# Two-layer attention and expert trunk: exit norms from running sums, value weights loaded ahead of the sums, and a new order of the first attention's chunks

## What was changed

The closing layer norms no longer use the statistics instruction. The addition of the sums also gives each row's sum, ScalarE squares the deviations and sums them, GpSimd takes the power, and VectorE does the centring and the scaling in both layers (before, in layer 1, ScalarE scaled and GpSimd shifted). The first value weights are loaded ahead of the sums and split by ScalarE and VectorE during the last expert. TensorE turns the last hidden tile between the halves of the product before it, and transposes the next normed tile inside a value unit. In the first attention, head 0's decay sums come ahead of the last two value units, outputs alternate with chunk states, and ScalarE copies them out. The lines left out declare buffers and semaphores, and move the slots of a path for experts with over 128 rows.

```diff
                     n = n0 + m
                     if n == 1:
                         sp.wait_ge(par_loaded, 16 * 7)
-                    if n == fox0:
+                    if n == fox0 + 1:
                         load_sums(0)
...
-                    if L == 0 and t < 2:
-                        for q in (2 * t, 2 * t + 1):
-                            pool.wait_ge(w_high, CHUNKS * fox0 + q + 1)
-                            w, high, low = split_chunk(fox0, q)
-                            pool.tensor_tensor(low, w, high.bitcast(F32), ALU.subtract).then_inc(w_low, 1)
+                    pool.wait_ge(row_var, T * L + t + 1)
+                    pool.tensor_scalar(ln_r[:, t, 0:1], ln_mv[:, t, 1:2], LN_EPS, None, ALU.add).then_inc(ln_stats, 1)
                     inverse_deviation(2 * L + 1, t)
-                    if L == DEPTH - 1 and t:
-                        shift(t - 1)
-                if L == DEPTH - 1:
-                    shift(T - 1)
...
                 u0, src, _, _ = tails[L]
                 for s in range(T):
+                    if s == T - 1:
+                        pe.wait_ge(o_ev, 4 * H_A)
                     unit(u0 + s, frees=1 if s == T - 1 else 0)
...
-                def down(e):
-
-                    for h in range(2):
+                def down(e, halves=(0, 1)):
+
+                    for h in halves:
...
@@ -854,15 +848,17 @@
                         if e >= 1:
                             pe.wait_ge(hid_done, E * L + e)
                         wide(ps[:, 3, :], xgT[:, e % 2, :, :], "up", e)
-                    if e == E - 1:
-                        pe.wait_ge(ht_ev, E * L + e)
-                        pe.wait_ge(hid_done, E * L + e + 1)
-                        turn_hidden(hid).then_inc(ht_done, 1)
                     if e >= 1:
                         pe.wait_ge(ht_ev, E * L + e)
                         if 2 <= e < E:
                             pe.wait_ge(y_ev, 2 * (E * L + e - 1))
-                        down(e - 1)
+                        if e == E - 1:
+                            down(e - 1, (0,))
+                            pe.wait_ge(hid_done, E * L + e + 1)
+                            turn_hidden(hid).then_inc(ht_done, 1)
+                            down(e - 1, (1,))
+                        else:
+                            down(e - 1)
                     if e < E - 1:
                         pe.wait_ge(hid_done, E * L + e + 1)
                         turn_hidden(hid).then_inc(ht_done, 1)
...
-            for u in range(2 * H_A, U_GLA_TAIL):
-                unit(u, frees=1 if u % T == T - 1 else 0)
...
-            for s in (ev_act, ev_dve):
-                pe.wait_ge(s, sum(1 for x_ in units[:U_GLA_TAIL] if x_[3] == ("act" if s is ev_act else "dve")))
-            decay_sums(0)
+            def chunk_states(h, t):
+                if t == 0:
+                    if h == 0:
+                        pe.wait_ge(*taken(U_GLA_TAIL - 2))
+                        pe.wait_ge(*taken(U_GLA_TAIL - 1))
+                    else:
+                        pe.wait_ge(st_done, 7 * h - 1)
+                    pe.wait_ge(kt_ev, h + 1)
+                elif t == 1:
+                    pe.wait_ge(att_ev, h + 1)
+                else:
+                    pe.wait_ge(st_done, 7 * h + 2 * t - 2)
+                for c in range(CPT if t < T - 1 else 1):
+
+                    mm = pe.matmul(ps[:, KV_BANKS[t % 2] + c, 0:DV],
+                                   k_tok[c * CH:(c + 1) * CH, t, :],
+                                   mix[c * CH:(c + 1) * CH, t, h * DV:(h + 1) * DV], start=True, stop=True)
+                mm.then_inc(kv_done, 1)
+
+            def head_output(h, t):
+                if 4 * h + t >= 2:
+                    pe.wait_ge(o_ev, 4 * h + t - 1)
+                pe.wait_ge(att_ev, h + 1)
+                pe.wait_ge(st_done, 7 * h + 2 * t + 1)
+                mm = pe.matmul(ps[:, 6 + t % 2, 0:DV], att[:, t, :], mix[:, t, h * DV:(h + 1) * DV], start=True,
+                               stop=False, skip_group_check=True)
+                for c in range(CPT):
+                    n = CPT * t + c
+                    if n:
+                        mm = pe.matmul(ps[c * CH:(c + 1) * CH, 6 + t % 2, 0:DV],
+                                       q_a[:, h, n * CH:(n + 1) * CH], states[:, n, :],
+                                       start=False, stop=True, skip_group_check=True)
+                mm.then_inc(o_done, 1)
+
+            for u in range(2 * H_A, U_GLA_TAIL):
+                if u == U_GLA_TAIL - 2:
+                    decay_sums(0)
+                unit(u, frees=1 if u % T == T - 1 else 0)
             for h in range(H_A):
                 b = h % 2
-                if h + 1 < H_A:
-                    decay_sums(h + 1)
                 pe.wait_ge(decayed, 3 * (h + 1))
                 if h:
                     pe.wait_ge(kt_ev, h)
+                else:
+                    pe.wait_ge(*taken(U_GLA_TAIL - 4))
+                    pe.wait_ge(*taken(U_GLA_TAIL - 3))
                 for t in range(T):
                     mm = pe.transpose(ps[:, 2, t * P:(t + 1) * P], k_end[:, b, t * P:(t + 1) * P], ident[:, :])
                 mm.then_inc(kt_done, 1)
...
-                pe.wait_ge(kt_ev, h + 1)
-                for t in range(T):
...
-                    if t == 1:
-                        pe.wait_ge(att_ev, h + 1)
-                    elif 2 * h + t >= 2:
-                        pe.wait_ge(st_done, 7 * h + 2 * t - 2 if t else 7 * h - 1)
-                    for c in range(CPT if t < T - 1 else 1):
-
-                        mm = pe.matmul(ps[:, KV_BANKS[t % 2] + c, 0:DV],
-                                       k_tok[c * CH:(c + 1) * CH, t, :],
-                                       mix[c * CH:(c + 1) * CH, t, h * DV:(h + 1) * DV], start=True, stop=True)
-                    mm.then_inc(kv_done, 1)
-                pe.wait_ge(att_ev, h + 1)
-                for t in range(T):
-                    if 4 * h + t >= 2:
-                        pe.wait_ge(o_ev, 4 * h + t - 1)
-                    pe.wait_ge(st_done, 7 * h + 2 * t + 1)
-                    bank = ps[:, 6 + t % 2, 0:DV]
-                    mm = pe.matmul(bank, att[:, t, :], mix[:, t, h * DV:(h + 1) * DV], start=True, stop=False,
-                                   skip_group_check=True)
-                    for c in range(CPT):
-                        n = CPT * t + c
-                        if n:
-                            mm = pe.matmul(ps[c * CH:(c + 1) * CH, 6 + t % 2, 0:DV],
-                                           q_a[:, h, n * CH:(n + 1) * CH], states[:, n, :],
-                                           start=False, stop=True, skip_group_check=True)
-                    mm.then_inc(o_done, 1)
...
-            pe.wait_ge(o_ev, 4 * H_A)
+                if h + 1 < H_A:
+                    decay_sums(h + 1)
+                chunk_states(h, 0)
+                for t in range(1, T):
+                    chunk_states(h, t)
+                    head_output(h, t - 1)
+                head_output(h, T - 1)
             tail(0)
             router(0)
             experts(0)
 
-            for s in range(T + 1):
-                if s < T:
-                    pe.wait_ge(ln_ready, T + s + 1)
-                    transpose_tile(TP_L0, s, H)
-                if s >= 1:
-                    pe.wait_ge(tp_dve, 2 * (4 * TP_L0 + s))
-                    mm = narrow(s - 1, gkf)
-                    if s == T:
-                        mm.then_inc(fl_done, 1)
-                    unit(U_FOX + s - 1, frees=1 if s == T else 0)
+            for t in range(T):
+                if t == 0:
+                    pe.wait_ge(ln_ready, T + 1)
+                    transpose_tile(TP_L0, 0, H)
+                pe.wait_ge(tp_dve, 2 * (4 * TP_L0 + t + 1))
+                mm = narrow(t, gkf)
+                if t == T - 1:
+                    mm.then_inc(fl_done, 1)
+                unit(U_FOX + t, ks=range(K // 2))
+                if t < T - 1:
+                    pe.wait_ge(ln_ready, T + t + 2)
+                    transpose_tile(TP_L0, t + 1, H)
+                unit(U_FOX + t, frees=1 if t == T - 1 else 0, ks=range(K // 2, K))
             for u in range(U_FOX + T, U_PAIRS):
                 unit(u, frees=1 if u == U_PAIRS - 1 else 0)
                 if u == U_FOX + T:
...
+                    if e == E - 1 and L == 0:
+                        split(fox0)
...
-                if L == DEPTH - 1:
-                    for t in range(T):
-                        act.wait_ge(ln_centred, t + 1)
-                        act.wait_ge(ln_rstd, (2 * L + 1) * T + t + 1)
-                        act.mul(H[:, t, :], H[:, t, :], ln_r[:, t, 1:2]).then_inc(ln_scaled, 1)
+                for t in range(T):
+                    act.wait_ge(row_mean, T * L + t + 1)
+                    if t:
+                        act.wait_ge(row_var, T * L + t)
```

(69 more changed lines are left out.)

## What the kernel has to compute

```python
def gla_mixer(x, w_in, w_gk, b_gk, norm_g, w_out):
    ...
    proj = x @ w_in
    q, k, v, g, gr = jnp.split(proj, [HK, 2 * HK, 2 * HK + HV, 2 * HK + 2 * HV], axis=-1)
    gk = jax.nn.log_sigmoid((gr @ w_gk + b_gk).astype(jnp.float32)) / GLA_GATE_NORM
    ...
    bc = jnp.cumsum(to_chunks(gk, GLA_DK), axis=3)
    b_last = bc[:, :, :, -1:, :]
    q_dec = qc * jnp.exp(bc)
    k_inv = kc * jnp.exp(-bc)
    k_end = kc * jnp.exp(b_last - bc)
    ...
    attn = jnp.where(causal, jnp.einsum('bnhcd,bnhsd->bnhcs', q_dec, k_inv), 0.0)
    o_intra = jnp.einsum('bnhcs,bnhsv->bnhcv', attn, vc)
    kv_chunk = jnp.einsum('bnhcd,bnhcv->nbhdv', k_end, vc)
    ...
    def step(state, inp):
        kv_n, dec_n = inp
        return state * dec_n[..., None] + kv_n, state
    _, states = lax.scan(step, init, (kv_chunk, chunk_decay))
    o_inter = jnp.einsum('bnhcd,nbhdv->bnhcv', q_dec, states)
    o = (o_intra + o_inter)...
    o = o * lax.rsqrt(jnp.mean(jnp.square(o), axis=-1, keepdims=True) + RMS_EPS) * norm_g
    o = o * jax.nn.silu(g)
    return o @ w_out

def reference(x, ...):
    h = x
    for layer in range(DEPTH):                    # DEPTH = 2
        mix = gla_mixer(h, ...) if layer < N_A_LAYERS else fox_mixer(h, k_sh, v_sh, cum_sh, ...)
        h = layer_norm(ALPHA * h + mix, ln_g[layer, 0], ln_b[layer, 0])
        ffn = grouped_moe(h, ...)                 # 16 experts, top 2 inside the best of 4 groups
        h = layer_norm(ALPHA * h + ffn, ln_g[layer, 1], ln_b[layer, 1])
        if layer == N_A_LAYERS - 1:
            k_sh, v_sh, cum_sh = fox_shared_kv(h, kv_w, forget_bias)
    return h
```

## Baseline

| what | us |
|---|---|
| three timed runs: lowest, median, highest | 1307.54, 1307.79, 1307.9 |
| the profiled execution's own time | 1310.27 |
| its span on the core | 1308.5 |
| TensorE busy (products) | 1190.7, 91% |
| VectorE busy | 922.6, 71% |
| ScalarE busy | 691.4, 53% |
| GpSimd busy | 191.0, 15% |
| mean granted TensorE clock | 0.949 of full |

### Its profile

One profiled execution on the slowest core, in us unless ns is written; L12 is line 12 of the kernel. 1 busy time (PEld: TensorE's weight loads), 2 busy tenths in 40 slices (PEclk: granted clock), 3 DMA queues, 4 the chain that ended last, 5 costly groups with the idle time before them and its releaser, 6 DMA issues.

```text
span 1308.5 us, 14917 instructions
## 1 busy us (share of the span) xinstructions
PE 1190.7 (91%) x5712; PEld 950.3 (73%) x5713; DVE 922.6 (71%) x1327; ACT 691.4 (53%) x846; POOL 191.0 (15%) x145
## 2 busy tenths in 40 slices
PE   7998899957999999996899999999849999999991
PEld 5785478855888888875787766778737888888870
DVE  5243645656999999987624545674777999999885
ACT  4322324225777777773224544563237777777751
POOL 1000010110222212213001000000211122222103
PEclk9999899967999999999799999999859999999996
DMA  7131013066999999997013420321448999999951
GB/s 269 65 129 65 1 36 126 33 256 218 342 366 371 380 366 369 372 341 268 2 65 114 144 82 17 108 87 65 187 192 315 363 364 377 374 376 365 369 205 64
DMA packets 64876, 281.46 MB, mean 215 GB/s; under 512 B 11510, under 2 KB 11766, under 8 KB 40226
## 3 DMA queue, kind: packets, MB, share of 16 engines
q1 hardware_dynamic: 48672, 247.48, 50.0%
q0 software_dynamic: 12288, 28.42, 7.5%
q10 hardware_dynamic: 3842, 4.57, 1.0%
HBM read 270.91 MB, written 25.20 MB: 226 GB/s over the span
## 4 chain that ended last, share of the span: by engine, by line
PE 80%; DVE 9%; DMA 5%; issue 2%; ACT 2%; POOL 2%; POOLq 0%; DVEq 0%; SPq 0%
PE ps L685 22%; PE ps L687 21%; PE ps L686 21%; DMA ring<-in_moe_w_up_dram 2%; DVE ring_r L1469 2%; PE ps L798 2%; PE ps L734 2%; PE ps L1056 2%; PE ps L1066 2%; PE ps L679 1%; PE ps L1079 1%; PE ps L807 1%; DMA ring<-in_kv_w_dram 1%; DVE arena L1890 1%; DMA arena<-h_rows,tokv 1%
## 5 line engine op out<-in xcount | busy, mean ns | idle before, releaser
L1469 DVE TENSOR_TENSOR ring_r<-ring,ring_r 128x2048 fp32r<-128x2048 f32 x128 | 291.8, 2286 | 6.8 <-ACT ring_r L1221 6.5
L1221 ACT CAST ring_r<-ring 128x2048 fp32r<-128x2048 f32 x128 | 241.4, 1928 | 9.8 <-DMA ring<-in_moe_w_gate_dram 9.2
L686 PE MATMUL ps<-ring_r,xgT_r 128*128 128x512 f32 x528 | 207.5, 393 | 0.0
L1221 ACT CAST high_r<-ring 128x2048 fp32r<-128x2048 f32 x64 | 121.8, 1914 | 94.1 <-DMA ring<-in_moe_w_up_dram 94.1
L1469 DVE TENSOR_TENSOR ring_r<-ring,high_r 128x2048 fp32r<-128x2048 f32 x64 | 146.1, 2294 | 26.4 <-ACT high_r L1221 25.9
L571 POOL DMA_INDIRECT sum_rows<-arena,tokv x28 | 58.4, 2086 | 392.5 <-ACT arena L1271 392.5
L686 PEld LDWEIGHTS ps<-ring_r,xgT_r 128*128 128x128 f32 x528 | 100.4, 190 | 19.1
L685 PE MATMUL ps<-ring_r,xgT_r 128*128 128x512 f32 x272 | 109.0, 401 | 0.0
L685 PE MATMUL ps<-high_r,xgT_r 128*128 128x512 f32 x256 | 104.4, 408 | 2.8 <-DVE xgT_r L1673 2.8
L687 PE MATMUL ps<-ring_r,xgT_r 128*128 128x512 f32 x272 | 106.0, 390 | 0.0
L685 PE MATMUL ps<-featT,ring_r 128*128 128x512 f32 x256 | 103.9, 406 | 0.0
(11 more groups left out here) (262 smaller groups left out, 2220.5 us busy)
## 6 DMA issues: line engine op xcount, KB each, us to landing
ring<-in_moe_w_gate_dram SPq DMA_DIRECT2D x64, 1024.0 KB, 10.9
ring<-in_moe_w_up_dram SPq DMA_DIRECT2D x64, 1024.0 KB, 12.7
ring<-in_moe_w_down_dram SPq DMA_DIRECT2D x64, 1024.0 KB, 11.9
ring<-in_gla_w_in_dram SPq DMA_DIRECT2D x6, 2048.0 KB, 8.0
ring<-in_kv_w_dram SPq DMA_DIRECT2D x4, 2048.0 KB, 13.7
ring<-in_fox_w_qg_dram SPq DMA_DIRECT2D x4, 2048.0 KB, 7.9
ring<-in_gla_w_out_dram SPq DMA_DIRECT2D x2, 2048.0 KB, 7.9
h_rows<-arena POOLq DMA_DIRECT2D x8, 512.0 KB, 6.4
```

The source lines that it names most:

```text
L686: pe.matmul(o, left[0], right[1], start=False, stop=False)
L1221: act.copy(high, w).then_inc(half_high, 1)
L1469: dve.tensor_tensor(low, w, high.bitcast(F32), ALU.subtract).then_inc(half_low, 1)
```

## Measured

Run time went down by 2.2%.

The changed kernel takes 1278.99 us (median of four runs, 1276.71 to 1279.43) where the kernel before took 1307.85 us in the same runs: a ratio of 0.9775, 95% interval 0.9758 to 0.9792, so 28.9 us less. The profiled execution took 1278.98 us.

What follows compares the result with a forecast made beforehand. TensorE sets the pace nearly everywhere, and the change acts in three stretches where it waits: 12 + 9 + 9.5 = 30.5 us off 1307.8, and 1 us for the clock, give 1276 us, range 1264 to 1289.

Steps and rivals of the forecast that it cites:

- 12 us off the first attention: First attention: output copies to ScalarE, early head 0 decay and outputs mixed with chunk states save about 12 us in all.
- 9 us off the first exit: First exit: the first gate-weight product, at 627.99 us before, should come near 619, and about 9 us stay.
- 9.5 us off the last exit: Last exit: 24.6 us from first addition to last shift become some 17; with the 2 us hole, about 9.5 us go.
- 1 us for the clock: No place named: 1 us more comes off the kernel for the earlier clock recovery.
- head 0 starts some 4 us earlier: First attention: with its decay computed under the last two value units, head 0 should start some 4 us earlier.
- a head takes about 11.5 us: First attention: a head should take about 11.5 us where the mean was 13.4.
- the serial updates: First attention: serial state updates hold back some of the gain of about 12 us; no separate size given.
- the later tiles are TensorE's own work: Value stage behind the first exit: TensorE's own work sets the later tiles, so about 9 us of gain stay.
- TensorE's wait for the last expert's hidden tile: Before the first exit: turning that tile between two product halves fills a hole like the 2.09 us one before the last exit.
- strongest way to the other side: ScalarE awaits value weights before the last result's copy, first exit 10 us later; its queue costs attention: 1310 us; slower 0.03.
- The transfer of the value weights and the split behind it: First exit: loading value weights before the sums takes the 12.37 us transfer and the split behind it off the path.
- The first value unit: Behind the first exit: TensorE starts it without waiting for the second tile, with the gate-weight product near 619 us.

## Afterwards

### Why the total came out as predicted, and which term did not

The prediction took 12 us off the first attention, 9 us off the first exit, 9.5 us off the last exit and 1 us for the clock, from 1307.8 to 1276 us; 1278.99 us was measured, a ratio of 0.9775 (0.9758 to 0.9792). Direction and total hold; one term was about twice too large. In the profiled executions the three stretches gave 26.8 us where 30.5 were predicted. That the total still came within 3 us owes something to luck, in stages that the prediction did not count.

**The main cause.** Three stretches in which TensorE waited got shorter: in the profiled executions the attention by 12.1 us, the first exit with its value stage (the products with the value weights behind it) by 4.4 us, and the last expert with the last exit by 10.3 us, of 31.3 us between the two spans. The output copies have to be off VectorE for the first: with them put back there, and ScalarE's weight split ahead of its squares again, the kernel took 1294.48 us. Taking the norm's sums with the additions is needed for the exits: with the statistics instruction put back it took 1286.07 us.

**Attention: right in size, incomplete in its reason.** The prediction said that head 0 starts some 4 us earlier and that a head takes about 11.5 us, because copies leave VectorE's queue and outputs mix with chunk states; measured were 4.4 us, and 46.1 us for four heads instead of 53.8. The earlier start is read from the traces; no run put head 0's decay sums back. Of the 7.7 us in the heads, neither edit gives the whole alone. With the copies on VectorE and the new order the heads took 62.3 us; with the copies on ScalarE and all outputs behind the chunk states, 51.9 us and 1285.65 us in all. The alternation stretches the state updates by waits on chunk states, and pays only when the outputs made meanwhile are also copied meanwhile. The prediction expected the serial updates to hold some of it back. What the trace shows besides is a new wait: VectorE stands 2.03 us in each of the first three heads before its weight split, because ScalarE now does its part of that split behind the squares.

The clock has a share here that the prediction did not give it. Behind TensorE's waits for copies the granted clock fell to the lower of its two levels, and over the four heads it was 0.90 in the kernel before and 0.96 in the changed kernel. As an estimate from these two figures, 53.8 x 0.10 less 46.1 x 0.04, up to 3.5 of the 7.7 us are the clock; no run separates it from the waits. The prediction's 1 us for the clock was a term of its own with no place named, and no run shows it.

**First exit: 9 us predicted, 4.4 us measured; this is the term that failed.** The prediction put the gain at the first gate-weight product, which opens the value stage, and said that it would stay, since the later tiles are TensorE's own work. At that product 7.1 us had been won (20.3 less the 13.2 of before the exit), 6.7 of them behind the first addition of the exit, from where it took 13.2 us instead of 19.9. Four steps of the prediction did not come out:

- TensorE's wait for the last expert's hidden tile, 2.42 us here before, was counted as a gain. The hole was filled with other products, but ScalarE's split of the value weights now stood in its queue ahead of its copy of the last result. The weights landed at 586.96 us and the copy came at 590.75, 15.5 us after the last expert's gate activation, where it had come after 604.00 - 588.41 = 15.6. With the split moved behind the copy it came after 13.0 us, and with the hole put back after 15.6 us: the filled hole was worth nothing here. This is the mechanism that the prediction named as its strongest way to the other side, at a quarter of the 10 us that it gave it.
- The transfer of the value weights and the split behind it should have left the path. They got shorter and stayed on it: the chain of waits has 10.06 us of the transfer instead of 12.37, and then 1.06 us of ScalarE's split and 3.50 us of VectorE's.
- The first value unit should have started without waiting for the second tile. It does not wait for that tile, but TensorE still stands 4.76 us ahead of the gate-weight product. The first tile's transposes end at 602.61 us, and ScalarE takes them at 605.43, because the squares of the fourth tile, which wait for VectorE's addition, stand ahead in its queue. That is 2.8 us, read from the trace only; no run moved the squares.
- The value stage gave 2.6 us back: from the first gate-weight product to the cumulative sums it took 43.2 us instead of 40.6. The second tile is no longer transposed ahead of it but inside it. Behind the last gate-weight product the stage took 14.3 us instead of 13.1; there a weight split of 4.62 us on VectorE now holds up the gate's additions, and TensorE waits 0.95 us for a copy behind them. That was read from the two traces only; no run undid this order alone.

What did hold in this stretch: the value weights should be loaded and split early. With the old load order, the split behind the last result and the subtractions on GpSimd, put back together, the kernel took 1285.95 us; counted from the last expert's gate activation the weights came 8.7 us later, and VectorE's passes stood at 3.31 and 3.37 us beside GpSimd's subtractions where they take 1.28 us without. The row sums hold too: with the statistics instruction back, the way from the first addition to the gate-weight product took 16.8 us instead of 13.2.

**Last exit: 9.5 us predicted, 10.3 us measured.** Four tiles take 16.5 us instead of 24.6, and the prediction said some 17. The sums account for most of that: with the statistics instruction back, and all else as changed, the four tiles took 22.1 us. The remaining 2.5 us go, by difference, to the scaling and shift that left ScalarE and GpSimd. The filled hole gives 2.2 us; with it put back this exit began 3.9 us later, because the granted clock also fell, and the kernel took 1284.25 us.

**The rest.** 4.5 us of the 31.3 between the two spans lie in stages that the change doesn't touch and in the tail. Kernels with the same program up to there reached the last expert of layer 0 between 575.25 and 576.82 us, and the tail from the last pass to the end of the span was 7.6 us before, 5.6 us after and 3.0 us with the statistics instruction back. Nothing here explains that tail. The spans differ by 31.3 us and the medians by 28.9, because the profiled execution of the kernel before took 1310.27 us, 2.4 above its median.

### What to carry to other kernels

When work is moved to an engine with idle time, look at what already stands in that engine's queue: a copy that another engine waits for should not come behind a wait for a transfer, or behind work that can be late. A reordering can be worth nothing, or be a loss, until its partner edit is made, so test the pair as well as each part. A row sum taken in an addition that is made anyway saved VectorE two passes over half a tile each, 5.6 us over the four tiles of the last exit, where its passes set the pace; the squares went to ScalarE, beside them.

### What the runs showed of the hardware

- Two additions over 128x512 halves that also sum their rows took 1.30 us with their reads of the accumulator, and two plain ones 1.28 us: each addition is 0.68 to 0.69 us, and the read of 0.08 us starts together with the next addition. The statistics instruction took 1.29 us for its two passes over a tile, and 0.21 us to aggregate. The Trainium skill, "VectorE: DVE Perf Modes", section "Two Vector instructions with no wait between them", says that an operation which also writes out its accumulator is two instructions; the trace agrees, with the row of 0.08 us beside each addition.
- VectorE's pass over 128x1024 with two inputs took 1.28 us, and 3.31 and 3.37 us while GpSimd subtracted. The Trainium skill, "SBUF — State Buffer", section "SBUF: two separate sides", says that a VectorE operation with two inputs in SBUF and a GpSimd operation that reads SBUF share a port pair as an exclusive lock, which is held for a whole instruction. The trace agrees in that each pass grew by about 2 us beside subtractions of 5.64 us for two.
- The granted clock fell to 0.66 of full, between its two levels of 1.2 and 2.4 GHz, over the 5 us behind a wait of 2.21 us ahead of the last exit in one kernel, and stayed at 1.00 from 1260 to 1272 us behind the like wait of 2.09 us in the kernel before. Behind a wait of 3.85 us in the attention it was 0.50 over 5.5 us. A hole of some 2 us can thus cost more than its length, and need not.
